# Other-half cast tiles fetched among the own tiles, row sums moved within the iteration, query fillers placed ahead of the first scores

### Which function is being tuned?

```python
hn = rmsnorm(h, norm_in); proj = hn @ w_in            # columns q|k|v|g_attn|cb|cc|cx|g_conv
attn = gqa_attention(q, k, v, q_norm, k_norm, tables) * silu(g_attn)   # 8 q heads, 2 kv heads of 128
conv = short_conv(cb, cc, cx, conv_w, conv_b) * silu(g_conv)           # cb * conv3(cc * cx), width 3
h = h + concat([attn, conv]) @ w_out
return rmsnorm(h, norm_final)
```

### What was edited?

Three edits. Ten homes for cast tiles in place of six: the new first four are the still empty second halves of V1 and KT, and t = 0 to 5 are issued at f = 8 to 13, t = 6 at 15, t = 8 and 9 at 16, t = 7 at 17; t = 10 to 15 stay at f = t + 12 and reuse homes 4 to 9. As V1's second half holds cast tiles at first, its columns of ones are set at f = 19, and the first values wait for that. The row sums of the other half (VectorE `front_ms`, POOL `front_pow`) of iteration f + 1 are moved to iteration f: last in VectorE's, and behind the key power but ahead of the DMA issues in POOL's. On TensorE, slot 31 is moved in two parts around the last k_transposes, and seven of block 0's filler halves (query projection of block 1) are issued before scores(0), four ahead of q_transposes and three behind it; steps 0 and 1 then have no filler and step 2 has its remaining ones.

```diff
-XT_AT = {13: (0,), 14: (1,), 15: (2,), 16: (4, 5), 17: (3,)}
+XT_AT = {8: (0,), 9: (1,), 10: (2,), 11: (3,), 12: (4,), 13: (5,), 15: (6,), 16: (8, 9), 17: (7,)}
+XT_AT.update({t + 12: (t,) for t in range(10, NOT)})
-MS_AT = {18: (17,), 19: (18, 19)}
-MS_AT.update({f: (f,) for f in range(20, NFR)})
-XT_AT.update({t + 12: (t,) for t in range(6, NOT)})
+MS_AT = SQ_AT
+FIRST_HALVES = 7
-    XTF = [PG[:, 2 * i:2 * i + 2, :].rearrange("p a b -> p (a b)") for i in range(2)]
+    XTF = [V1[:, i, NOT:NKT, :].rearrange("p a b -> p (a b)")[:, 0:2048] for i in range(2)]
+    XTF += [KT[:, i, OWN:S] for i in range(2)]
+    XTF += [PG[:, 2 * i:2 * i + 2, :].rearrange("p a b -> p (a b)") for i in range(2)]
     XTF += [MIX[:, i, :] for i in (5, 4, 10, 11)]
+    def xt_home(t):
+        return t if t < 10 else t - 6
...
 # TensorE, kv_project
-                    pe.wait_ge(d_xt[(t - NOT) % NXT], 16 * ((t - NOT) // NXT + 1))
+                    pe.wait_ge(d_xt[xt_home(t - NOT)], 32 if t - NOT >= 10 else 16)
...
 # TensorE, after gate_project(0)
+            wait_conv_read(pe, N1 - 3)
+            conv_project(N1 - 1, range(8))
             pe.wait_ge(a_kt, NPAIR - 1)
             k_transposes(NPAIR - 1, 5)
-            wait_conv_read(pe, N1 - 3)
-            conv_project(N1 - 1, range(KC))
+            conv_project(N1 - 1, range(8, KC))
+            for half in range(4):
+                fill(0, 0, half)
             pe.wait_ge(v_qn, NPAIR + 1)
             q_transposes(0, 4)
+            for half in range(4, FIRST_HALVES):
+                fill(0, 0, half)
...
+                        pe.wait_ge(a_kt, NPAIR)
+                        pe.wait_ge(p_ones, 1)
-                    for hq in range(fill_upto(k, s), fill_upto(k, s + 1)):
+                    for hq in range(max(fill_upto(k, s), 0 if k else FIRST_HALVES), fill_upto(k, s + 1)):
...
 # VectorE, iteration f
-                for i in MS_AT.get(f, ()):
-                    front_ms(i)
...
                     k_post((f - 4) // 2)
+                for i in MS_AT.get(f, ()):
+                    front_ms(i)
...
 # POOL
-                if t < 2:
-                    pool.wait_ge(v_hn, 1)
-                elif t < 4:
-                    pool.wait_ge(s_tr, NOT - 2 + t)
-                elif t < NXT:
+                if 4 <= t < 6:
+                    pool.wait_ge(v_hn, HALO + 1)
+                elif 6 <= t < 8:
+                    pool.wait_ge(s_tr, NOT - 6 + t)
+                elif 8 <= t < 10:
                     pool.wait_ge(v_hn, NOT + 1)
-                else:
-                    pool.wait_ge(s_kv, NOT + t - NXT + 1)
+                elif t >= 10:
+                    pool.wait_ge(s_kv, NOT + t - 5)
...
+                if f >= 3 and f % 2 == 1:
+                    qk_pow((f - 3) // 2)
                 for i in MS_AT.get(f, ()):
                     front_pow(i)
-                if f >= 3 and f % 2 == 1:
-                    qk_pow((f - 3) // 2)
...
+                if f == 19:
+                    pool.wait_ge(s_kv, NOT + 2)
+                    pool.memset(V1[:, :, NOT:NKT, 128:130], 2.0).then_inc(p_ones, 1)
                 for t in XT_AT.get(f, ()):
                     load_xt(t)
```

More of the change, by code:

```diff
@@ L189, in build_program @@
     WKV = MIX[:, 12:16, :].rearrange("p a b -> p (a b)").rearrange("p (k c) -> p k c", k=KC)
-    XTF = [PG[:, 2 * i:2 * i + 2, :].rearrange("p a b -> p (a b)") for i in range(2)]
+    XTF = [V1[:, i, NOT:NKT, :].rearrange("p a b -> p (a b)")[:, 0:2048] for i in range(2)]
+    XTF += [KT[:, i, OWN:S] for i in range(2)]
+    XTF += [PG[:, 2 * i:2 * i + 2, :].rearrange("p a b -> p (a b)") for i in range(2)]
     XTF += [MIX[:, i, :] for i in (5, 4, 10, 11)]
     XT = [b.rearrange("p (k c) -> p k c", k=KC) for b in XTF]
-    NXT = len(XTF)
     GCOL = GT[:, 0, 0:KC]
@@ L259, in build_program @@
         d_wkv = [sem("d_wkv%d" % i) for i in range(4)]
-        d_xt = [sem("d_xt%d" % i) for i in range(6)]
+        d_xt = [sem("d_xt%d" % i) for i in range(10)]
         d_gcol = sem("d_gcol")
@@ L320, in build_program @@
         p_init = sem("pool_init")
+        p_ones = sem("pool_ones")
         p_pow = sem("pool_front_pow")
@@ L460, in kv_project @@
                     else:
-                        lhsT = XT[(t - NOT) % NXT][:, kc, :]
+                        lhsT = XT[xt_home(t - NOT)][:, kc, :]
                     ins = pe.matmul(out=PS[:, bank, :], lhsT=lhsT, rhs=WKV[:, kc, :],
@@ L1178, in load_xt @@
             def load_xt(t):
-                if t < 2:
-                    pool.wait_ge(v_hn, 1)
-                elif t < 4:
-                    pool.wait_ge(s_tr, NOT - 2 + t)
-                elif t < NXT:
+                if 4 <= t < 6:
[3 more added lines that the diff above has]
+                elif 8 <= t < 10:
                     pool.wait_ge(v_hn, NOT + 1)
-                else:
-                    pool.wait_ge(s_kv, NOT + t - NXT + 1)
-                pool.dma_start(out=XTF[t % NXT], in_=x_otht[t]).then_inc(d_xt[t % NXT], 16)
+                elif t >= 10:
+                    pool.wait_ge(s_kv, NOT + t - 5)
+                h = xt_home(t)
+                pool.dma_start(out=XTF[h], in_=x_otht[t]).then_inc(d_xt[h], 16)
             def load_conv(wi):
@@ L1202, in _ @@
                                in_=wkv_d[c]).then_inc(d_wkv[c], 16)
-            pool.memset(V1[:, :, :, 128:130], 2.0)
+            pool.memset(V1[:, :, 0:NOT, 128:130], 2.0)
             pool.memset(MHALF, -0.5).then_inc(p_init, 1)
```

### Where does the old version spend its time?

The page is one execution under the profiler, slowest core; times in us unless marked ns, Lnnn a source line. Parts: engine busy times, 40 slices in busy tenths (PEclk is TensorE's granted clock), DMA queues, the critical chain, the costliest instruction groups (busy, mean ns, idle before and its releaser), DMA issues.

```text
span 1552.8 us, 34814 instructions; the slowest of 8 cores (1548.9 to 1552.8 us)
## 1 busy us (share of the span) xinstructions
PE 1491.9 (96%) x13410; PEld 954.5 (61%) x13648; DVE 547.5 (35%) x1173; ACT 804.4 (52%) x1162; POOL 123.1 (8%) x188
## 2 busy tenths in 40 slices
PE   3899999899999999999999999999999999999997
PEld 2454444666677776777767777677776776444443
DVE  3776525312421333224322252223421333333333
ACT  3652544355566566666666666656666567111111
POOL 1211322000000000000000100000000011000000
PEclk9999999999999999999999999999999999999999
DMA  9848997111011211202201421120220138344432
GB/s 236 216 165 189 254 240 192 29 22 37 21 22 22 56 22 22 49 8 42 41 17 22 76 56 22 22 49 9 42 45 13 22 54 161 137 159 163 153 145 109
DMA packets 30549, 130.40 MB, mean 84 GB/s; under 512 B 3890, under 2 KB 6194, under 8 KB 21554
## 3 DMA queue, kind: packets, MB, share of 16 engines
q0 software_dynamic: 12240, 44.08, 17.0%
q1 hardware_dynamic: 18148, 84.07, 15.8%
HBM read 155.43 MB, written 16.78 MB: 111 GB/s over the span
## 4 chain that ended last, share of the span: by engine, by line
PE 89%; DMA 5%; DVE 2%; issue 2%; ACT 0%; POOL 0%; DVEq 0%; SPq 0%; POOLq 0%; ACTq 0%
PE PS L515 25%; PE PS L548 15%; PE PS L490 15%; PE PS L677 14%; PE PS L535 14%; PE PS L462 4%; DMA MIX<-x_oth 2%; DMA MIX<-x_own 1%; PE PS L437 1%; DMA MIX<-gin 1%; DVE MIX L878 1%; DMA WQA<-wq 1%; PE PS L484 0%; PE PS L477 0%; DMA MIX<-wkv 0%
## 5 line engine op out<-in xcount | busy, mean ns | idle before, releaser
L815 ACT ACTIVATE PG<-PS,SMALL 128x1024 bf16<-128x1024 f32 x512 | 570.3, 1114 | 379.1 <-PE PS L535 378.2
L515 PE MATMUL PS<-HN,WR 128*128 128x512 bf16 x1750 | 438.9, 379 | 2.5
L548 PE MATMUL PS<-V,PG 128*128 128x129 bf16 x4096 | 316.7, 220 | 0.9 <-ACT PG L815 0.8
L548 PEld LDWEIGHTS PS<-V,PG 128*128 128x128 bf16 x4096 | 267.1, 98 | 78.3 <-issue 2.0
L515 PEld LDWEIGHTS PS<-HN,WR 128*128 128x128 bf16 x1792 | 171.4, 98 | 192.2
L490 PEld LDWEIGHTS PS<-WQA,HN 128*128 128x128 bf16 x4096 | 246.7, 98 | 46.8 <-issue 2.5
L490 PE MATMUL PS<-WQA,HN 128*128 128x128 bf16 x4096 | 265.4, 219 | 1.5 <-DMA WQA<-wq 1.5
L677 PE MATMUL PS<-HN,MIX 128*128 128x512 bf16 x754 | 175.0, 379 | 0.7
L535 PE MATMUL PS<-QT,KT 128*128 128x512 bf16 x433 | 135.9, 381 | 5.6 <-DVE QT L962 1.4
L535 PE MATMUL PS<-OGQ,KT 128*128 128x512 bf16 x435 | 135.7, 379 | 4.1
L677 PEld LDWEIGHTS PS<-HN,MIX 128*128 128x128 bf16 x768 | 75.1, 98 | 90.6
(11 more groups left out here) (120 smaller groups left out, 1176.9 us busy)
## 6 DMA issues: line engine op xcount, KB each, us to landing
WR<-wcv POOLq DMA_DIRECT2D x28, 512.0 KB, 5.8
MIX<-x_own SPq DMA_DIRECT2D x11, 1024.0 KB, 10.3
WQA<-x_own SPq DMA_DIRECT2D x10, 1024.0 KB, 6.1
MIX<-x_oth SPq DMA_DIRECT2D x10, 1024.0 KB, 17.8
TAB<-tabq SPq DMA_DIRECT2D x32, 256.0 KB, 2.8
WQA<-x_oth SPq DMA_DIRECT2D x6, 1024.0 KB, 14.7
HN<-wout POOLq DMA_DIRECT2D x12, 512.0 KB, 11.6
WR<-x_own SPq DMA_DIRECT2D x6, 1024.0 KB, 4.8
```

Source lines behind the costliest of these rows:

```text
L515: ins = pe.matmul(out=PS[:, conv_bank(n), :], lhsT=WC[w_home(wi)][:, kc, :], rhs=HN[:, b, kc, :], start=(kc == 0), stop=(kc == KC - 1))
L548: ins = pe.matmul(out=PS[:, 4 + qt // 2, (qt % 2) * 256:(qt % 2) * 256 + 129], lhsT=PT[e % 3][:, i, qt * 128:(qt + 1) * 128], rhs=V1[:, h ...
L815: act.activation(out=PT[e % 3], in_=PS[:, 2 * (e % 2):2 * (e % 2) + 2, :], func=AF.Exp, bias=NEGB, scale=1.0).then_inc(a_ex, 1)
```

### What were the times without the change?

| | us |
|---|---|
| median of 3 runs | 1554.82 (1554.63 to 1739.61) |
| profiled execution | 1554.37 |
| its span, slowest core (6) | 1552.8 |
| spans of the eight cores | 1548.9 to 1552.8 |
| TensorE matmul busy in the span | 1491.9 (96%) |
| ScalarE busy | 804.4 |
| VectorE busy | 547.5 |
| POOL busy | 123.1 |

### What was predicted before the run?

TensorE was taken to set the time, so only its idle time could change. Core 5, slowest: 1551.1 - 2.4 (keys) - 1.8 (fillers) + 1.5 (weight 4) = 1548.4, plus 1.6 outside the span: 1550.0 us, range 1545.5 to 1554.5.

### Did it help?

Change in run time: -0.43%.

| | before | after |
|---|---|---|
| median of 10 runs | 1555.06 | 1548.43 us |
| ratio, 95% interval | | 0.9957 [0.9946, 0.9968] |
| spans of the eight cores | 1548.9 to 1552.8 | 1542.7 to 1547.0 us |
| TensorE idle, slowest core | 60.9 | 43.5 us |

The kernel is 6.6 us (0.4%) faster; 1550.0 was predicted, with a range of 1545.5 to 1554.5.

What follows compares the result with a forecast made beforehand.

Steps and rivals of the forecast that it cites:

- Cast tiles: Other half's token stage: early fetches end the keys' waits (3.1 us core 6, 2.4 core 5) and core 6's 1.5 us weights' wait.
- The share from 80 to 120 us: DMA share where five cast tiles join the own tiles: from 0.41 to 80%, at no cost.
- the third rival: Own tiles squeezed at 77 to 120 us, costing something once landing passes some 17 us: 1558 us; chance 0.10.
- Row sums: POOL's DMA issues wait for one more row sum; weight 4 goes out 2.85 us later, costing +1.5 us (bounds 0 to 2.85).
- the wait of 1 to 2 us near 174 us: Sign of being right: TensorE waits 1 to 2 us at its first matmul with convolution weight 4.
- Rival (a): Weight 4 in time, as cast tile 6 no longer precedes it and x_oth was served alone before: 1548.5 us; chance 0.25.
- a landing at 172.5: Weight 4's landing if queues share evenly, after twice 6.3 us: no stall, sum 1.5 us lower; not the forecast's choice.
- Fillers: First scores: seven halves ahead remove two waits, 1.0 us idle at values(0); gain 3.4 us on core 6, 1.8 on core 5.
- Sum: Core 6 at 1546.3 us, core 5 slowest at 1548.4, plus 1.6 outside the span: 1550.0 us.

Runs made afterwards that it cites:

- e1: The kernel before with only the ten cast homes and early cast-tile fetches, row sums and first scores as before: 1551.55 us, ratio 0.9976.
- e6: The changed kernel with cast tiles 0 to 5 issued in two bursts of three, at f=8 and f=9: 1549.95 us, ratio 0.9958 to the kernel before.
- e9: The changed kernel with the row sums' move undone, early cast tiles and early fillers kept: 1548.73 us, ratio 0.9960 to the kernel before.
- e2: The kernel before with only the row sums' move: 1554.91 us, ratio 0.9994.

### Why the prediction held, and which term was off

**Cast tiles.** Right. The keys' waits went, on all eight cores, and the weights' wait on core 6 with them; e1 shows the cause, as it changes nothing but where cast tiles lie and when they are issued. The share from 80 to 120 us came to 0.87, not 0.80, and x_own landed in up to 10.5 us (cores 1 and 2) where 11.6 was allowed for; e6 shows that 15.8 us is still covered, which puts the third rival's threshold of some 17 us beyond what a burst of three reaches. (The loop worked out for that rival adds up to 26.3 us, not 26.5; its 8.8 a tile stands.)

**Row sums.** VectorE's instruction order is the same in both kernels, line numbers aside, as the prediction said; POOL's issues moved by 2.95 us where 2.85 was worked out. The cost in the sum, +1.5 us for a late weight 4, did not come, nor did the wait of 1 to 2 us near 174 us that was named as a sign: **this term was mis-sized**. The bounds of 0 and 2.85 held the answer, 0, but the choice went by the row's 15.7 us as if it were a property of the load. The runs read as if it were the time until what was queued had been worked off. Over before, e1, e9 and the changed kernel, core 6 has landings of 15.7, 16.9, 15.8 and 12.7 us from issues at 157.65, 156.3, 158.8 and 160.6; that is instants of 173.4, 173.2, 174.6 and 173.3. The issue moved by 4.3 us and the landing by 1.4; counted from the issue of the x_oth tile beside it, the landing moved by 0.5 (14.4 to 14.9 us). Rival (a) had the right time, 1548.5, and its second reason (x_oth served alone before) fits these rows; its first (no tile queued behind) is refuted by e1.

The Trainium skill (DMA: Bandwidth & Descriptors, "Queues, rings and completion order") has an engine go round-robin between its queues. With even shares the prediction made that a landing at 172.5; on core 6 it was 173.3, nearer than the 176.2 of the row's latency. But the same reckoning fails for e1: there the cast tile goes out at 155.68 on core 6 with weight 4 behind it, twice 6.3 us gives 168.3, and it landed at 173.2. So the even share isn't borne out.

**Fillers.** Right in its parts: 3.4 us from scores(0) to scores(3), 1.0 us of idle time (0.92 measured), scores not held by the copy, clock 1.00. How much it gains depends on whether the clock would have fallen: it fell on 5 cores of 8 before, 7 with e1, 2 with e2, and on none in any kernel with fillers ahead. Alone it gained 2.6 us, between the 1.8 and the 3.4 worked out for the two kinds of core.

**Sum.** 1550.0 less the 1.5 us that did not come is 1548.5; 1548.43 was measured. Core by core, the sum without that term is 1544.8 for core 6 and 1546.9 for core 5; 1545.6 and 1545.7 were measured. On core 6 some 1.0 us is a stretch of lower clock (last section) that the sum did not have. That the total fits so well is partly luck: the slowest core was expected to be core 5 and was core 7, whose TensorE reached 80 us about 2.8 us later than before (its third own tile's transposes waited 3.88 us against 2.76, with a slow clock behind), ahead of anything the change touches, and which had that stretch of lower clock as well.

### What carries over to other kernels?

When a wait ends on a saturated DMA stage, count the engine time of the transfers that could be issued in a less loaded stage, and check the cover of those already there: here the tiles that left the full stage (12.6 us of engine time) cost nothing among own tiles with 13 us of cover each, and the keys' waits were gone. Don't price a transfer issued later by its old latency where the queues are full; ask what was ahead of it and what will be issued beside it: here the landing hardly moved for an issue up to 3 us later, and for one some 8 us later the wait was 3.2 to 8.5 us. And fillers placed ahead of a short dependent chain pay twice if the clock falls in that chain; leave enough of them for the step in which the second engine's latency shows.

### What did the runs show that was not expected?

A stall of 6.15 us on weight 4 was followed by 5.5 us at 1.2 GHz, which added 2.7 us to a slot of 3.6.

The granted clock has a further level between the two that are named at the start. On cores 6 and 7 of the changed kernel it is 0.81 in every half microsecond from 169 to 174 us, with TensorE busy throughout, while cores 4 and 5 are at 1.00:

```profile
170.00:174.00 4.00, 4.00 (x20) 1.80 (x19) 2.21 (x6) 2.23 (x3) 1.58 (x4) 0.81 1.06 260
...
170.00:174.00 4.00, 4.00 (x20) 1.84 (x19) 3.21 (x8) 3.45 (x11) 0.35 (x1) 0.81 1.00 207
```

In the kernel before, cores 4 and 5 have the same from 170 to 173 us. Core 4:

```profile
168.00:174.00 6.00, 6.00 (x30) 2.69 (x29) 3.91 (x9) 3.65 (x13) 1.59 (x3) 0.89 1.05 205
```

A wait ahead of it is not what the cores have in common: core 7 had waited 0.83 us at 157, core 6 nowhere more than 0.4 us since 80 us. It costs some 1.0 us (6 us at a mean of 0.83). What brings it on stays open.

The keys' waits were shorter with the row sums moved alone, 1.8 against 3.3 us, but the matmuls that wait last for the keys start at the same instant, 258.6 us in the mean of the eight cores, in both kernels. TensorE only came later. Its wait for the scaled weights near 157 us, 1.0 us in the mean against 0.4 before, is a part of that, and the two cores with the longest of these (1.9 and 2.1 us) have the shortest waits for the keys. Core 4:

```profile
157.18 6.16 PE L461 MATMUL PS<-MIX,PG 128*128 128x512 bf16 x20 [2.07 <-DVE MIX L893]
...
259.27 3.61 PE L461 MATMUL PS<-MIX 128*128 128x512 bf16 x16 [0.54 <-DVE QN L914]
```

So the shorter waits are no gain of the move.
